# A trunk of RWKV-7 and stick-breaking attention with sixteen routed experts: experts in pairs on the column halves of the array

## What was changed

Sixteen experts become eight pairs. A pair's two experts stand on the two column halves of the array: slots 0 to 63 belong to expert 2p, slots 64 to 127 to expert 2p + 1. A token's place is now its place in its expert (`chosen`, 256 x 16, in the place of `groups`), and the packed branch is taken when no expert has more than 64 tokens. `gather` has `pick` as its stationary operand and 512 channels moving (8 products in the place of 32); it gives rows, which ACT copies out (`xg`) and PE turns back with 8 transposes (`turn_rows`) before ACT copies them out again as `xe`, in plain f32. Every weight product is one plain f32 product of 64 stationary columns straight from the load buffer; nothing of the experts' weights is split. `combine` and its additions to `h` are now made for every pair, where they were made for every group.

Loads are pairs of 1 MB buffers (one for each expert of the pair): 24 loads a layer through seven such pairs of buffers, which also use the space of `w_ring`, `w_hi` and `w_lo`. `load_used` counts the loads that PE has finished, and SP waits for the one seven before.

```
+    SLOTS = P // 2
+    NP = E // 2
...
+    LOADS = [("in", 0, 0), ("in", 0, 1)]
+    for p in range(1, NP):
+        LOADS += [("in", p, 0), ("in", p, 1), ("down", p - 1, 0)]
+    LOADS.append(("down", NP - 1, 0))
+    NL = len(LOADS)
+    BUFS = 7
...
+                def first_use(q):
+
+                    before = base["attn"] + 16 if k else 16
+                    if k == 0 and q == 0:
+                        sp.wait_ge(rw["z_tok"], 4)
+                    elif k and q == 0:
+                        sp.wait_ge(at_["o_psum"], NC)
+                    elif q in (3, 4):
+                        sp.wait_ge(lo_ready, before - (2 if q == 3 else 0))
+                    elif q != 1 and (k or q != 2):
+                        sp.wait_ge(piece_used, before)
+
+                for i, (kind, p, half) in enumerate(LOADS):
+                    q = i % BUFS
+                    if i < BUFS:
+                        first_use(q)
+                    else:
+                        sp.wait_ge(load_used, k * NL + i - BUFS + 1)
...
             def split_next(m):
 
-                if m + HI < TOTAL:
+                if m + HI < (16 if m < 16 else TOTAL):
                     split_hi(m + HI)
...
-                with pe.If(most < P + 1):
+                with pe.If(most < SLOTS + 1):
                     packed_experts(k)
...
+                def gate_up(p, half, blocks):
...
+                    for i in blocks:
                         b = 4 * half + i
-                        m = three(PS[:, 4, :], xe_hi[:, b, :], xe_lo[:, b, :], wh[:, i, :], wl[:, i, :],
-                                  b == 0, b == NC - 1)
-                    m.then_inc(piece_used, 1)
...
+                        for c in range(2):
+                            m = nc.tensor.matmul(PS[rows(c), 4, :], xe[:, b, rows(c)], w[c][:, i, :],
+                                                 start=b == 0, stop=b == NC - 1)
+                    if blocks[-1] == 3:
+                        m.then_inc(load_used, 1)
...
                 stay_warm(8, 5)
+                turn_pick(0)
                 pe.wait_ge(moe_sems["gates_parts"], k * PER["gates_parts"] + 1)
-                gather_gates(k)
-                group(0)
-                with pe.Fori(1, G - 1) as g:
-                    group(g)
-                group(G - 1)
...
+                gather_gates(0)
+                turn_rows(0)
+                for p in range(NP):
+                    more = p < NP - 1
+                    if p and more:
+                        gather(k, p + 1)
+                        turn_pick(p + 1)
+                    gate_up(p, 0, (0, 1, 2, 3))
+                    if p == 0:
+                        gather(k, 1)
+                        turn_pick(1)
+                    if more:
+                        gather_gates(p + 1)
+                    gate_up(p, 1, (0, 1))
+                    if more:
+                        turn_rows(p + 1)
+                    gate_up(p, 1, (2, 3))
+                    if p >= 2:
+                        combine_rows(p - 2, 0)
+                    if p:
+                        down(p - 1)
+                    turn(p)
+                    if p >= 2:
+                        combine_rows(p - 2, 1)
```

More of the change, by code:

```diff
@@ L804, in rwkv_phase @@
+                for r in range(HI):
+                    next_dense(k, r)
             def rwkv_phase():
@@ L2272, in down @@
                     for a in range(2):
                         for f in range(NF):
-                            m = three(PS[:, a, :], hs_hi[:, f, :], hs_lo[:, f, :], wh[:, f, a, :], wl[:, f, a, :],
-                                      first and f == 0, last and f == NF - 1)
-                        if half_done and a == 0:
-                            m.then_inc(half_done, 1)
-                    m.then_inc(piece_used, 1)
-                def turn(e):
-                    pe.wait_ge(*ex(k, "hact", e * 2 + 2))
+                            for c in range(2):
+                                m = nc.tensor.matmul(PS[rows(c), a, :], hs[:, f, rows(c)], w[c][:, f, a, :],
+                                                     start=f == 0, stop=f == NF - 1)
@@ L2327, in packed_experts, with combine_rows @@
+                def combine_rows(p, j):
+                    if j:
+                        pe.wait_ge(s["added"], 4 * p + 2)
+                    else:
+                        pe.wait_ge(s["y_lo"], 2 * p + 2)
+                        pe.wait_ge(s["gates_out"], min(p + 4, NP))
+                        if p:
+                            pe.wait_ge(s["added"], 4 * p)
+                    for a in range(2):
+                        combine(p, j, a, 6 + a)
                 stay_warm(8, 5)
+                turn_pick(0)
@@ L2337, in packed_experts @@
+                pe.wait_ge(s["y_lo"], 2 * (NP - 1))
+                for j in (1, 0):
+                    if j == 0:
+                        pe.wait_ge(s["added"], 4 * (NP - 2))
+                    for a in range(2):
+                        combine(NP - 2, j, a, (2 if j else 6) + a, last=False)
+                down(NP - 1)
                 for a in range(2):
-                    pe.wait_ge(s["y_lo"], G + a)
+                    pe.wait_ge(s["y_lo"], 2 * NP - 1 + a)
                     for j in range(NT):
-                        combine(j, a, 4 + 2 * j + a)
+                        combine(NP - 1, j, a, (2 if j else 6) + a, first=False)
@@ L2378, in group @@
-                def group(g):
-                    for i in range(EG):
-                        e, n0 = g * EG + i, nb - 1 + 3 * i
-                        first = isinstance(g, int) and i == 0
-                        gate_up(g, n0 + first, 0)
-                        gate_up(g, n0 + 1 + first, 1)
-                        if not first:
-                            down(g, n0 + 2, e, isinstance(g, int) and i == 1, False)
-                        turn(e)
-                group(0)
-                with pe.Fori(1, G) as g:
-                    group(g)
```

689 lines of the change are left out of this document (310 added, 379 removed).

## The program it belongs to

```
def hier_moe(x, w_group, b_group, w_inner, b_inner, w_gate, w_up, w_down):
    gl = x @ w_group + b_group                      # 4 groups, the best one
    gval, gidx = top_k(softmax(gl), 1)
    il = x @ w_inner + b_inner                      # 4 experts in each, the best two
    ival, iidx = top_k(softmax(il of that group), 2)
    weight = gval * ival / sum(ival)
    gates = one_hot(expert) * weight                # 256 x 16, two entries in a row
    h = silu(x @ w_gate[e]) * (x @ w_up[e])         # 1024 -> 256, for every expert e
    h = h * gates[:, e]
    return sum over e of h @ w_down[e]              # 256 -> 1024
```

## The kernel as it stood

| | |
|---|---|
| median of 3 runs | 820.56 us (818.63 to 821.97) |
| the profiled execution, its own time | 829.55 us |
| its span (first to last instruction) | 827.8 us |
| PE busy | 750.1 us, 91% of the span |
| DVE busy | 570.2 us, 69% |
| ACT busy | 423.6 us, 51% |
| weights by SP's queue | 142.28 MB, 51.1% of the 16 DMA engines |
| expert stage of `moe0` / `moe1` | 305.3 to 475.9 / 652.3 to 819.7 us |

### Its profile

The page is one execution under the profiler, slowest core; times in us unless marked ns, Lnnn a source line. Parts: engine busy times, 40 slices in busy tenths (PEclk is TensorE's granted clock), DMA queues, the critical chain, the costliest instruction groups (busy, mean ns, idle before and its releaser), DMA issues.

```text
span 827.8 us, 15725 instructions
## 1 busy us (share of the span) xinstructions
PE 750.1 (91%) x6533; PEld 616.6 (74%) x6533; DVE 570.2 (69%) x657; ACT 423.6 (51%) x439; POOL 91.7 (11%) x110
## 2 busy tenths in 40 slices
PE   1899999899888899999999789999798899999995
PEld 1666677787776787878787589977678778787873
DVE  4867968337656647797979664776446287979795
ACT  3435534425432526675767554665343266666663
POOL 9800430301301000000000000121100000000000
PEclk9999989999998989999999899999897799999998
DMA  9923342000033508898989715442081098989881
GB/s 248 306 99 101 105 176 84 4 4 4 4 105 100 180 0 295 290 328 278 327 278 334 256 53 184 135 140 102 1 264 42 22 317 289 330 276 327 275 296 53
DMA packets 97735, 145.18 MB, mean 175 GB/s; under 512 B 4744, under 2 KB 70448, under 8 KB 97664
## 3 DMA queue, kind: packets, MB, share of 16 engines
q1 hardware_dynamic: 96848, 142.28, 51.1%
q0 software_dynamic: 816, 1.90, 1.0%
HBM read 143.11 MB, written 1.05 MB: 174 GB/s over the span
## 4 chain that ended last, share of the span: by engine, by line
PE 76%; DVE 14%; ACT 5%; issue 4%; DMA 1%; DVEq 0%; ACTq 0%; SPq 0%
PE ps L1760 17%; PE ps L1762 15%; PE ps L1761 15%; PE ps L2241 4%; DVE w_lo L1084 4%; PE ps L1744 3%; DVE w_lo L1224 2%; PE ps L1803 2%; PE ps L1915 2%; PE ps L2148 1%; PE ps L2289 1%; PE ps L1922 1%; PE ps L2214 1%; PE ps L1908 1%; ACT ps L656 1%
## 5 line engine op out<-in xcount | busy, mean ns | idle before, releaser
L645 ACT ACTIVATE w_hi<-w_ring 128x2048 fp32r<-128x2048 f32 x80 | 153.1, 1915 | 119.1 <-PE ps L1762 96.7
L1084 DVE TENSOR_TENSOR w_lo<-w_ring,w_hi 128x2048 fp32r<-128x2048 f32 x80 | 184.6, 2317 | 32.8 <-PE ps L1762 31.2
L1224 DVE TENSOR_TENSOR w_lo<-w_ring,w_hi 128x2048 fp32r<-128x2048 f32 x48 | 109.1, 2288 | 6.2 <-PE ps L1762 5.8
L703 ACT ACTIVATE w_hi<-w_ring 128x2048 fp32r<-128x2048 f32 x48 | 92.0, 1916 | 37.5 <-PE ps L1762 37.5
L1760 PE MATMUL ps<-w_hi,xe_hi 128*128 128x512 f32 x256 | 103.0, 403 | 5.9 <-DVE xe_lo L1242 2.9
L1762 PE MATMUL ps<-w_hi,xe_lo 128*128 128x512 f32 x256 | 100.7, 393 | 0.0
L1761 PE MATMUL ps<-w_lo,xe_hi 128*128 128x512 f32 x256 | 100.4, 392 | 0.0
L1760 PE MATMUL ps<-w_hi,xa_hi 128*128 128x512 f32 x128 | 55.1, 431 | 14.0 <-DVE xa_lo L1396 8.9
L1760 PEld LDWEIGHTS ps<-w_hi,xe_hi 128*128 128x128 f32 x256 | 48.4, 189 | 17.7 <-DVE xe_lo L1242 3.1
L1760 PE MATMUL ps<-w_hi,hs_hi 128*128 128x512 f32 x128 | 53.1, 415 | 7.0 <-DVE hs_lo L1256 4.0
L1762 PEld LDWEIGHTS ps<-w_hi,xe_lo 128*128 128x128 f32 x256 | 48.4, 189 | 10.7
(11 more groups left out here) (346 smaller groups left out, 1513.2 us busy)
## 6 DMA issues: line engine op xcount, KB each, us to landing
w_ring<-in_moe_w_gate_dram SPq DMA_DIRECT2D x64, 512.0 KB, 4.0
w_ring<-in_moe_w_up_dram SPq DMA_DIRECT2D x64, 512.0 KB, 5.0
w_ring<-in_moe_w_down_dram SPq DMA_DIRECT2D x64, 512.0 KB, 5.0
w_ring<-in_rw_w_rkv_dram SPq DMA_DIRECT2D x24, 512.0 KB, 5.4
w_ring<-in_w_kv_dram SPq DMA_DIRECT2D x16, 512.0 KB, 4.9
w_ring<-in_rw_w_out_dram SPq DMA_DIRECT2D x8, 512.0 KB, 6.4
w_ring<-in_sb_w_q_dram SPq DMA_DIRECT2D x8, 512.0 KB, 4.7
w_ring<-in_sb_w_out_dram SPq DMA_DIRECT2D x8, 512.0 KB, 4.3
```

The source lines that it names most:

```text
L645: nc.scalar.activation(whi[n % HI][:, :, :], w_ring[n % RING][:, :, :], ACT.Copy).then_inc(hi_ready, 1)
L703: nc.scalar.activation(whi[n % HI][:, :, :], w_ring[slot][:, :, :], ACT.Copy).then_inc(hi_ready, 1)
L1084: nc.vector.tensor_tensor(wlo[n % LO][:, :, :], w_ring[n % RING][:, :, :], whi[n % HI][:, :, :].bitcast(f32), ALU.subtract).then_inc(lo_re ...
L1224: nc.vector.tensor_tensor(wlo[n % LO][:, :, :], w_ring[n % RING][:, :, :], whi[n % HI][:, :, :].bitcast(f32), ALU.subtract).then_inc(lo_re ...
```

## Forecast, written ahead of the run

PE was taken to bound the kernel, with DMA next. Stages saving 64 us and mixture heads 3 made 67 us off the median of 820.6, forecasting 753 us, range 733 to 785.

## On the chip

The kernel now needs 7.6% less time.

The changed kernel takes 759.7 us (median of 4 runs, 755.9 to 764.4) where the kernel before takes 821.3 in the same series (818.6 to 824.7): a ratio of 0.9245, 95% interval 0.9198 to 0.9293, or 61.6 us less. The forecast was 753, with a range of 733 to 785. The profiled execution took 757.6 us, with a span of 755.8.

What follows compares the result with a forecast made beforehand.

Steps and rivals of the forecast that it cites:

- The weight products: Expert stages: the two column halves run side by side, 0.855 us per block of both experts, 10.3 us a pair.
- The rival that ended slower: Weight products: half-width overlap fails at 512 columns, each block takes 1.71 us, kernel 917 us; chance 0.05.
- A change of mode: Going into half-width products and out again costs PE about 0.3 us; 30 stretches a layer, 9 us.
- better than counted: Rival: mode change hidden behind running products, 9 us less a layer, about 731 to 735 us; chance 0.12.
- The pair: A full pair of experts on PE: 10.3 products + 5.5 around them + 1.2 mode changes = 17.0 us.
- The stage: Each layer's expert stage: pairs and tail sum to 135 us, plus 2, 137 us; both stages save 64 us.
- that tail: Stage end after pair 7's gate and up: 4.9, wait 2.7, combine 1.9, down 3.7, half-size steps and additions 3.2 us.
- the 2 us added in a lump: Added to the stage's sum of 135 us for other waits, judged from the old kernel's count, 161 of 170.6.
- The loads: Expert weight loads, 6.0 us each at 350 GB/s, stay hidden by seven loads ahead, 8 us to spare at worse rate.
- The other rivals: Loads bind: about 770 us, chance 0.10; PE waits in every pair: 777, 0.12; packed branch not taken: near 1136, 0.01.
- The head: Before each mixture's experts: ACT's split gone saves 2.5 us, added routing steps cost 1; 3 us saved in both layers.
- The sum: Whole kernel: 64 us from stages plus 3 from heads, 67 us off the median of 820.6, giving 753 us.

## Review

### Why the prediction was right, step by step

- **The weight products:** 0.855 us for a block of both experts. Measured 3.58 / 4 = 0.895 with the change of mode in it, and 7.02 / 8 = 0.878 in one stretch of eight blocks. Full overlap at 512 columns, into one bank. The rival that ended slower falls with the two starts 6 to 7 ns apart. Its mechanism can be had, but by order alone: with eight records of a half in a row part of the overlap goes.
- **A change of mode:** 0.3 us for a round trip; two more cost 0.66, two fewer saved 0.55. The price was right, and so was what it depends on, the number of stretches and not of products. So the rival "better than counted" falls: the change isn't hidden behind running products. The Trainium skill's rule in "TensorEngine Tiling (Array Packing)", Key Properties, that a new mode drains the engine, agrees with this.
- **The pair:** forecast 17.0, measured 16.92.
- **The stage:** forecast 137, measured 138.7 and 138.5. Pair 0 took 12.6 us, not 11.4 (PE waits 1.1 for `hact_s`, the second row of the waits); pair 1 14.7, not 15.1; pairs 2 to 6 84.7, not 85. The rest, 26.7, was counted as 23.5. The mis-sized term is that tail. The rest of PE while `y_hi` and `y_lo` are taken out was right (2.5 us, forecast 2.7). But the second half of pair 5's combine, 0.95, which stands ahead of that rest, was left out of the count; the combine behind the rest took 3.43 us and not 1.9, most of it at half clock; and from the last `down` to the last addition it was 3.7 and not 3.2. That the stage still came within 2 us of the forecast is partly luck: the 2 us added in a lump were taken from the old kernel's gap and not from these steps.
- **The loads:** hidden, as forecast, with more room: 364 GB/s or more, 5.76 us each at that rate, all landed before 720, where I had 350 and 6.0. The doubt that no row showed 350 for long was unfounded. The pair asks for 17.3 us of DMA in 16.9 of PE, so what hides the loads is the lead, and five buffers give enough of it.
- **The other rivals:** PE waits in no full pair, for a load or for another engine, and the packed branch is taken in both layers (the trace has L2245 throughout).
- **The head:** 2.5 us a layer from ACT's split, shown by the traces and by the copy put back. The steps added to the routing were forecast at +1 a layer. From the square to the first weight product moe0 takes 0.6 us more, but the clock is in that: the 32 products of the logits took 5.53 us before and 3.73 after (granted clock 0.64 and 1.00), the gather of after 3.07 where one at full clock takes 1.87. Without both it is about 1.2. In moe1 the clock covers it. `ffn_row` made no wait: moe1's `xs` starts 2.9 us behind the first square in both kernels (582.56 - 579.63, and 621.20 - 618.26). Zero, as taken.
- **The sum:** forecast 67 (stages 64, head 3), measured 61.6 by the medians. The stages gave 61.3 and not 64, by pair 0 and the tail (1.2 us each, the lump set against the tail). With the head's 5.1, less 1.2 a layer for the routing, I get 64 by the traces; the 2 to 3 us to the medians lie inside the interval of the ratio (58 to 66 us). (The forecast was written 753; 820.6 - 67 is 753.6.)

### To carry to other kernels

Products of two small problems that share the array by column halves run at twice the rate only if the program's order lets the engine see both: alternate them, or keep at most four records of one half in a row. Going into the half-width mode and out again costs about 0.3 us, so put foreign products before or behind a stretch, not in it. Before an instruction is moved to save such a cut, ask what hides its wait at its old place: with the gates behind the stretch, taking the two cuts out saved 3 us a stage; with the gates ahead of it the stage became 7.1 us longer. Between these two versions lie 10.1 us a stage: 7.1 of waits and, with PE at half clock behind two of them, 3.4.

### What the runs showed that I had not expected

- PE starts a record of the other column half out of its turn, beside the first of four records that stand before it, but not beside the first of eight (sixteen records: 5.42 us with eight in a row, 3.71 by fours, 3.65 in turns).
- A rest of PE of 1.8 us was followed, in some pairs, by 1.7 us of loss at 1.2 GHz, and one of 2.5 at the end of a stage by five products 0.43 apart in place of 0.23. In other pairs the same rest of 1.8 left the clock up. So here a short wait in a busy stage cost up to twice its length.
- One core's loads ran at 358 to 398 GB/s in five of the page's slices on end (95 us), and still at 361 and 372 in two windows with three buffers: buffers bought a lead and not a rate.
- Where a phase's last load falls among the buffers decides when the next phase's first weights can be issued: with five pairs of buffers 38.6 us later than with seven, and the attention ended 10 us later.
